# Another order of the same instructions in a hybrid decoder layer on 8 cores

**Profiler page.** The page is one execution under the profiler, slowest core; times in us unless marked ns, Lnnn a source line. Parts: engine busy times, 40 slices in busy tenths (PEclk is TensorE's granted clock), DMA queues, the critical chain, the costliest instruction groups (busy, mean ns, idle before and its releaser), DMA issues.

```text
span 353.5 us, 5416 instructions; the slowest of 8 cores (349.0 to 353.5 us)
## 1 busy us (share of the span) xinstructions
PE 332.5 (94%) x2014; PEld 291.0 (82%) x2014; DVE 244.7 (69%) x419; ACT 219.8 (62%) x409; POOL 65.8 (19%) x48
## 2 busy tenths in 40 slices
...
GB/s 171 323 323 309 202 121 59 207 218 150 178 135 144 226 145 247 155 172 127 133 11 179 122 145 182 114 145 71 84 96 52 126 142 243 279 242 274 305 137 63
DMA packets 28953, 59.71 MB, mean 169 GB/s; under 512 B 3280, under 2 KB 3792, under 8 KB 28928
## 3 DMA queue, kind: packets, MB, share of 16 engines
...
## 4 chain that ended last, share of the span: by engine, by line
PE 66%; DVE 11%; ACT 8%; DMA 7%; issue 3%; SPq 2%; ACTq 0%; DVEq 0%
PE pj L679 17%; PE pj L681 17%; PE pj L680 17%; DMA x_raw<-xq 4%; DVE w_l L1151 4%; PE pv L868 3%; DMA w_raw<-w 3%; PE tp L690 3%; ACT xt L967 2%; PE sc L846 2%; PE sc L845 2%; PE sc L679 2%; PE sc L681 1%; PE sc L680 1%; ACT x_h L959 1%
## 5 line engine op out<-in xcount | busy, mean ns | idle before, releaser
L1061 POOL TENSOR_TENSOR w_l<-w_raw,w_h 128x512 fp32r<-128x512 f32 (+1 forms) x44 | 65.6, 1500 | 274.9 <-ACT w_h L875 274.9
L875 ACT ACTIVATE w_h<-w_raw 128x512 fp32r<-128x512 f32 (+1 forms) x152 | 89.1, 625 | 23.3 <-DMA w_raw<-w 20.0
L679 PE MATMUL pj<-w_h,x_h 128*128 128x256 f32 (+2 forms) x272 | 85.5, 314 | 6.1 <-DVE w_l L1151 3.4
L1151 DVE TENSOR_TENSOR w_l<-w_raw,w_h 128x512 fp32r<-128x512 f32 (+1 forms) x108 | 78.0, 749 | 13.8 <-ACT w_h L875 13.3
L681 PE MATMUL pj<-w_h,x_l 128*128 128x256 f32 (+2 forms) x272 | 82.5, 303 | 0.0
L680 PE MATMUL pj<-w_l,x_h 128*128 128x256 f32 (+2 forms) x272 | 82.5, 303 | 0.0
L679 PEld LDWEIGHTS pj<-w_h,x_h 128*128 128x128 f32 x272 | 52.7, 194 | 8.9 <-DVE w_l L1151 3.6
L680 PEld LDWEIGHTS pj<-w_l,x_h 128*128 128x128 f32 x272 | 52.7, 194 | 2.4 <-issue 0.5
L681 PEld LDWEIGHTS pj<-w_h,x_l 128*128 128x128 f32 x272 | 52.6, 193 | 1.7
L679 PE MATMUL pj<-x_h,w_h 128*128 128x512 f32 x112 | 44.9, 401 | 0.0
L681 PE MATMUL pj<-x_h,w_l 128*128 128x512 f32 x112 | 44.0, 393 | 0.0
(11 more groups left out here) (216 smaller groups left out, 567.3 us busy)
## 6 DMA issues: line engine op xcount, KB each, us to landing
w_raw<-w SPq DMA_DIRECT2D x148, 256.0 KB, 3.5
...
```

The lines of the kernel that those rows point to most:

```text
L679: pe.matmul(dst, a_h, b_h, start=start, stop=False)
L875: return act.activation(dst, src, ACT.Copy, scale=scale)
L1061: pool.tensor_tensor(slot_at(w_l, m), slot_at(w_raw, m), f32(slot_at(w_h, m)), ALU.subtract)\
L1151: dve.tensor_tensor(slot_at(w_l, m), slot_at(w_raw, m), f32(slot_at(w_h, m)), ALU.subtract)\
```

**Starting point.**

| what | before |
|---|---|
| time, median of 2 runs | 356.83 us (356.16 to 357.51) |
| the profiled execution's own time | 355.52 us |
| its span, on the slowest core (core 6) | 353.5 us |
| spans of the 8 cores | 349.0 to 353.5 us |
| PE busy | 332.5 us, 94% of the span |
| DVE busy | 244.7 us, 69% |
| ACT busy | 219.8 us, 62% |
| POOL busy | 65.8 us, 19%, 44 splits of 1500 ns |
| DMA | 59.71 MB, mean 169 GB/s |

**Task.**

```python
hn = rms_norm(x, norm_pre)
q, k, v, z_attn, f_logit, u_pool, z_pool = split(hn @ w_in)      # 1024 x4, 16, 1024, 1024 columns
log_f = log_sigmoid(f_logit + b_f)                               # per head and token
# 16 heads of 64; c = cumsum(log_f) over the tokens; causal
pr = softmax(q @ k.T * scale + c[t] - c[s]);  attn = (pr @ v) * silu(z_attn)
# 4 groups of 256 channels, trailing windows of 2, 4, 8, 16 tokens
pool = ((windowed_mean(u) - u) @ w_pool) * pool_scale * silu(z_pool)
mix = concat(attn, pool) @ w_out
h = x + rms_norm(mix, norm_post)
out = h + sigmoid(h @ w_pg) * (p @ w_pe)
```

**Patch.** Only the text ORDER differs: the same events in another sequence, with other marks on some of the splits. Two lines of it each:

```diff
 ORDER = """
...
-shift,15 dp *oa,1,0 +oa,0,0 op,1,0,1 +oa,1,1 +oa,2,0 collect,14 +pe,1,0 exp,15 norm,15 +pe,0,0 op,1,0,2 op,1,0,3
...
-oa,7,1 +oa,7,1 +g,0,0 pe,0,0,1 +pe,0,1 pe,1,0,1 mix +g,1,0 ht,0,0,0 ht,1,0,0 *g,0,2 !ht,0,0 g,1,0,0 g,0,0,0
...
+values,15 pe,0,0,0 oa,4,0 oa,4,1 oa,5,0 oa,5,1 oa,6,0 gated,7,8 +g,0,1 oa,6,1 oa,7,0 oa,7,1 +pe,1,1
++g,0,0 +pe,0,1 pe,1,0,1 pe,0,0,1 mix +g,1,0 ht,0,0,0 !ht,0,0 ht,1,0,0 *g,0,2 +g,1,1 g,0,0,0 !pe,0,0 g,0,0,1
...
 """
```

More of the change, by code:

```diff
@@ L122 @@
 ORDER = """
[L123 to L132, removed]
@@ L138 @@
[L138 to L147, removed]
```

67 lines of the change are left out of this document (56 added, 11 removed).

**Predicted.** PE, busy 332.5 of 353.5 us, was taken as the bound, so only its idle time and lower-clock stretches could go. Terms of -0.4, -0.3, -1.2 and -2.1 summed to -4.0 us, giving 352.8 us (range 348.5 to 359.5).

**Effect.** The edit saved 1.1% of the run time.

The new order takes 352.15 us in the median (351.37 to 353.53) where the old one took 356.56 in the same rounds. The ratio is 0.989, with an interval of 0.9864 to 0.9916: 3.0 to 4.8 us less, clear of no change and under 2%. The forecast was 352.8. Executions in which the cores of one die were granted a clock of 0.81 to 0.92 and took longer are left out of all figures.

The account below looks back on a forecast made before the run.

Parts of the forecast that it names:

- The start, -0.4: Start: masks loaded behind a block of x let it land 0.41 us sooner; -0.4 us, bounds -0.8 to +1.2.
- 50 to 75 us, -0.3: At 50 to 75 us: the smallest of PE's three waits goes; -0.3 us, bounds -1.4 to +2.
- The middle, 0: Heads 1 to 12, 75 to 284 us: PE has no gap to give; 0, bounds 0 to +1.5 us.
- The last heads, -1.2: At 284 to 318 us: four splits off DVE win 2.6, POOL's blocking costs 1.4; -1.2 us, bounds -2.6 to +1.8.
- the first rival: From 296 us on: earlier PE work only waits longer for busy DMA loads; -1.5 us in all, 355.3 us; 20%.
- The end of oa, -2.1: End of oa: PE's wait for oa,5,1 and slow products after it go, half kept; -2.1 us, bounds -4.4 to 0.
- The g stage, 0 ± 0.5: g stage: sequence kept but for neighbours changing places, PE's work behind the last load the same; 0, within ±0.5 us.
- POOL's blocking of DVE: Rival, from scores,12 on: POOL's five more splits each stop DVE by 1.1 us; +3.4 us, 360.2 us; 13%.
- The clean case: Rival, whole kernel: cover holds, POOL's splits meet no DVE work, oa's 4.4 us go; -7.5 us, 349.3 us; 17%.

Follow-up runs that it names:

- the halves: Old order with only the new order's start (to about 75 us): 0.9983 of the old order's time; with only its tail (from about 275 us): 0.9959.
- The one edit that I had named as the cause: Old order with only the split of pe,1,1 moved from ahead of head 15's collect to behind the last gated: 0.9989 of the old order, 355.22 us.
- the small matmuls: Six unused matmuls added to the new order in PE's gap ahead of ht: 0.9894 of the old order, 350.34 us; three added to the old order: 0.9993.

**Why the prediction was right, and where it wasn't.**

The time, the sign and the size came as forecast, but in good part by luck. Half of the sum, the -2.1 at oa, came to nothing in the stage as a whole, and g lost 1.0 us or more. The start gave more than its term, and 1.3 us came from stretches in which PE is busy, which the sum didn't have.

- **The start, -0.4, was too small.** It measured -1.0 to -1.1 in PE's gaps. The block of x does land earlier, but that alone is worth nothing measurable. By the traces the gain lies in the order of the products: PE no longer waits for the last eviction of the first half. I had that in a bound only.
- **50 to 75 us, -0.3, had the wrong sign**: +0.1 to +0.2 us. Part of it is a port wait at a place that I hadn't looked at, DVE's split of 1.76 us beside POOL.
- **The middle, 0, held**: PE is busy 40.00 of 40.00 us, and in the mean of the cores the halves add up to the whole.
- **The last heads, -1.2, held in size**: 1.3 to 1.5 us of gaps, and giving four splits back costs 1.0 us there. Its working didn't hold. I had 2.6 us of DVE work off and 1.4 of blocking by POOL back. Blocking fell instead: from 275 us to oa's start DVE's stretched operations took 2.35 us more than their usual time before (three splits of 1.70, 0.92 and 1.79 us in place of 0.68 on core 0) and 1.6 in the new order, in the mean of the cores. So DVE was relieved of some 3 us (its splits there take 13.3 us before and 10.2 after on core 0), of which PE's gaps show about half; that the total fitted is luck. Nor is it worth 1.0 in time to keep the four splits off DVE, as PE then waits 0.6 us more from oa on, behind the load of cb: the first rival (gains given back to the loads) is part of the truth here.
- **The end of oa, -2.1, failed.** PE's wait for oa,5,1 was 2.78 us on one core of one execution and 0 to 1.3 on others. The mechanism was half right: behind oa,0,1 no core of either profile of the new order waits for a split of oa, where the old order's cores waited 0.9 us in the mean. But 0.6 us came back ahead of ht, and 0.7 and 0.2 us in the two profiles at oa,0,1. The one edit that I had named as the cause took 0.4 us off the time (-0.4 to 1.1); with it alone oa waits elsewhere. For the stage as a whole the bound of 0 was the right value: I took half of what one core showed, although the row of core 0 pointed to cores with little to lose there.
- **The g stage, 0 ± 0.5, failed.** g cost 1.0 to 1.5 us more, all of it clock. The split that I had followed from ahead of oa,5,1 to behind the last gated lands in the one stretch where DVE is the next to be waited for, ahead of mix, and oa's last products no longer wait for one of the splits there: the two make the gap longer. The third place of the order's rows shows it, four splits ahead of L1280 and not three, and the price of the lower level stands in the earlier trace rows; I didn't put the two together. That PE's gap is what costs the clock the small matmuls show; that the one split is enough for it no run shows.
- **Of the rivals**, POOL's blocking of DVE is real, at 78 us and in collect,15 (whose copy takes 1.19 us there), but it didn't decide the time: with four of POOL's splits on DVE the time is the same. A piece of op waited for POOL's split on one core of each profile, 0.66 and 0.14 us. The clean case was wrong in that the gap around mix grew.
- **The range.** Half of the bounds, as the prediction lists them, is -4.6 and +3.2 us, 352 to 360 from the old time, and not "about 350 to 356". And a change of 2% isn't what it takes to tell it from none here: the interval came out 0.9 us to either side.

The sum, from the first profile of the old order to the second of the new one, whose mean spans are 350.7 and 347.7: the gaps give -1.1 at the start, +0.1, -1.5 in the last heads and -0.1 from oa on, together -2.6; g's clock gives +1.0. What is left of the 3.0, 1.3 us, is a remainder and not a measurement: time in which PE is busy outside g. Some of it is the lower level that two cores of the old order's profile had in the last heads; the rest I haven't traced.
